# Attention gates and state space time steps: weights stationary in strips of output partitions, folded by a stacked identity

## The chip, the cores and the metric

The kernel runs on one core of a Trainium2 chip. The metric is the device time of one execution in microseconds; the median over several runs is compared.

## What is computed

One inference step of a two-layer decoder trunk, for 512 prompt tokens and 32 sample tokens (8 sequences of 4), 544 columns in all, in float32 with a model width of 1024. Layer 0 mixes tokens by native sparse attention, layer 1 by a Mamba-2 state space mixer; each is followed by a SwiGLU. The change touches two small projections of the normed activations:

```python
proj = h @ w_in                       # nsa_layer, h = rms_norm(x)
gate = jax.nn.sigmoid(gate.astype(jnp.float32)).reshape(b, t, 3, NSA_HEADS)
```

The last 48 columns of this projection are the attention gates, three for each of 16 heads, one for each branch of the attention. In the state space layer the last 32 columns of its input projection are the time steps of the 32 heads (with a bias and a softplus behind them).

## The kernel before

**Layout.** Activations lie transposed: hT holds 1024 features as 8 tiles (kt) of 128 partitions, 544 tokens along the free dimension. A product that fills a PSUM bank has 272 columns, half of the tokens. hT is the input times the norm's gain only; the factor 1/rms of each token (rstd, the same row in all partitions) comes in behind the products.

**Plain products.** All large projections are in units. A unit takes one 1 MB slot of weights and makes two output tiles of 544 columns by seven products of half size instead of eight (Winograd's form of Strassen's scheme). Each product is 4 matmuls of 128 x 128 weights and 272 columns (`product`, L346). In float32 a matmul leaves two records in the trace, so a unit is 28 matmuls and 56 records. ScalarE copies products 0 and 2 from PSUM (`copy_product`, L365), VectorE adds the others (`sum_products`, L373 to L389), GpSimd makes sums of the weight blocks (`weight_sums`, L396 to L405), VectorE makes sums of the moving blocks once per stage (`moving_sums`, L410 to L413, or L2528 to L2531 in the state space layer). Every one of these goes by semaphores; each engine works in the order in which the program was written. SP loads weight slots into a ring of four, each when the unit four places before has been used up.

**Norm.** ScalarE squares the tiles (L478); TensorE sums them with a matrix of ones in four strips of 32 output partitions (`pe_strips`, L497), ScalarE copies the four partial sums (`take_strips`, L483), TensorE adds them up with a full matrix of ones (L505), ScalarE takes the root (L487), VectorE inverts it (L470).

**Gates** (`p1_pe`, `p1_act`, `p1_dve`). The attention's input projection has ten units, u = 0 to 9. `gate_products` is called by TensorE at the start of u = 2. It first turns rstd from a row into columns, one per block of 128 tokens (five matmuls, L580), then multiplies with the activations as the stationary operand and 48 columns of weights as the moving one: five token blocks times 8 tiles, 40 matmuls (L584). The result has tokens as partitions. VectorE takes the columns of rstd with a minus sign at step 1 of u = 2 (L693, L694); ScalarE takes the exponential with that column as its scale at u = 3 (L670); VectorE completes the sigmoid at step 3 of u = 3 (L699, L700); TensorE spreads the sample tokens' gates to rows of heads at the start of u = 4 (L592).

**Time steps** (`p7_pe`, `p7_act`, `p7_dve`). Ahead of the twenty units of the state space input projection, TensorE multiplies the 32 columns of time step weights as the stationary operand, 8 tiles by 2 halves, 16 matmuls into partitions 0 to 31 of two banks (L2433). ScalarE copies them out (L2461). Only when they are done may VectorE make the sums of the moving blocks (L2528 to L2531), since the first sum overwrites half of hT; the third product of the first unit waits for these sums. The strips of squares for the norm stand between the second and the third product. At the end of the unit before, VectorE adds the residual (L2306) and scales the last tiles into hT (L465), and GpSimd makes the weight sums of the first unit meanwhile.

The two places in the code before, the first in `gate_products`, the second in `p7_pe`:

```python
for i in range(5):
    o, n = i * P, P if i < QT else NS
    for kt in range(KT):
        last = pe.matmul(ps[0:n, 6, 16 + i * 48:16 + (i + 1) * 48], hT[:, kt, o:o + n], wg[:, kt],
                         start=kt == 0, stop=kt == KT - 1)
...
for kt in range(KT):
    norm7.wait_scaled(pe, kt + 1)
    for h in range(2):
        last = pe.matmul(ps[0:SH, dt_bank + h, 0:HALF], w_dt[:, kt], hT[:, kt, h * HALF:(h + 1) * HALF],
                         start=kt == 0, stop=kt == KT - 1)
```

Of the kernel before, what the change touches and what calls it, by code (L numbers as in the profile page):

```python
# [13 lines left out]
F32 = mybir.dt.float32  # L14
# [5 lines left out]
P = 128  # L20
# [37 lines left out]
PAIRS = NB // 2  # L58

# [31 lines left out]
CONST_A, NA = columns([("ident", P), ("ones", P), ("window", 70), ("onecol", 7), ("eps", 1), ("qscale", KT)])  # L91
# [6 lines left out]
def const_a():  # L98
# [7 lines left out]
    c[:, CONST_A["eps"]] = EPS  # L106
    s = slopes()
# [73 lines left out]
def build(nc, t):  # L181
    ctx = ExitStack()
    with ctx:
        arena = ctx.enter_context(nc.sbuf_tensor("sbuf", [P, 52900], F32))
# [13 lines left out]
        def region(n):  # L198
            at = top[0]
            top[0] += n  # L200
            assert top[0] <= 52900, top[0]
            return arena[:, at:at + n]
# [245 lines left out]
        class Norm:  # L448
# [71 lines left out]
        rcol = region(8)  # L520
# [7 lines left out]
        g_mm, g_exp, g_done = [sem(f"gate_{n}") for n in (  # L528
            "products", "exp", "columns")]
# [39 lines left out]
        def p1_pe(pe):  # L569
            b11, _, b21, b22 = four_blocks(hT)  # L570
            wg = par[:, PAR["w_gate"]].rearrange("p (k c) -> p k c", k=KT)

            def gate_products():
                pe.wait_ge(n_r, 1)
                pe.wait_ge(par_in, 16)

                claim(pe, 6, in_ev, 10)
                for i in range(5):
                    o, n = i * P, P if i < QT else NS
                    last = pe.matmul(ps[0:n, 6, i:i + 1], rstd[0:1, o:o + n], ones[0:1, 0:1], start=True, stop=True)  # L580
                for i in range(5):
                    o, n = i * P, P if i < QT else NS
                    for kt in range(KT):
                        last = pe.matmul(ps[0:n, 6, 16 + i * 48:16 + (i + 1) * 48], hT[:, kt, o:o + n], wg[:, kt],  # L584
                                         start=kt == 0, stop=kt == KT - 1)
                last.then_inc(g_mm, 1)

            def gates_by_row():
                pe.wait_ge(g_done, 2)
# [28 lines left out]
            for u in range(10):  # L618
# [5 lines left out]
                if u == 2:  # L624
                    gate_products()
                if u == 4:
# [22 lines left out]
        def p1_act(act):  # L649
# [4 lines left out]
            for u in range(10):  # L654
# [10 lines left out]
                if u == 3:  # L665
                    act.wait_ge(g_mm, 1)
                    act.wait_ge(g_done, 1)
# [10 lines left out]
        def p1_dve(dve):  # L678
# [2833 lines left out]
```

## Time and profile before

| | |
|---|---|
| median of 3 runs | 2271.48 us (2270.11 to 2271.79) |
| span of the profiled execution | 2268.8 us |
| median less that span | 2.7 us |
| TensorE busy | 2153.3 us, 95% of the span, 11958 matmul records |
| TensorE weight loads busy | 1703.1 us, 75% |
| VectorE busy | 1340.2 us, 59% |
| ScalarE busy | 516.6 us, 23% |
| GpSimd busy | 801.5 us, 35% |
| moved by DMA | 236.59 MB, 104 GB/s over the span |

The span runs from the first to the last instruction of one profiled execution; a run's time holds some microseconds around it. The busy share of TensorE is an average over stages; whether time there sets the end is read from the chain of waits, which is followed back from the last instruction. In the page's table of forty slices the clock granted to TensorE is full in most; the second slice (57 to 113 us) shows 9 tenths, the first 8.

### The profile page before, as it was taken

Reading aid. Unit: us, or ns where it says so; the run is one execution under the profiler, and the core shown is the slowest. Engines: PE = TensorE matmul, PEld = TensorE weight load, DVE = VectorE, ACT = ScalarE, POOL = GpSimd, SP = SyncE. Lnnn points to the kernel's source line nnn. Section 1 sums busy time; section 2 is a strip of 40 time slices with the busy share of each in tenths; the row PEclk is TensorE's granted clock in tenths of the full one; section 3 lists DMA queues with packets and bytes.
Section 4 is the critical chain, followed back from the end, with each engine's and each line's share of the span. In section 5 each row is a group of like instructions: output and inputs, shape, how many; then the busy total and the mean of one; then the engine's idle time right before and its main releaser. Section 6 shows DMA issues by size and latency. Waiting matters only on the chain.

```text
span 2268.8 us, 33739 instructions
## 1 busy us (share of the span) xinstructions
PE 2153.3 (95%) x11958; PEld 1703.1 (75%) x11958; DVE 1340.2 (59%) x2172; ACT 516.6 (23%) x1195; POOL 801.5 (35%) x702
## 2 busy tenths in 40 slices
PE   8999999998897679999999999999998999999999
PEld 6867777887675458888888878888556778888887
DVE  4456878764884125645652258876898445556422
ACT  2112112113685212111100023232563011111000
POOL 3321000001211742534325235554694533434242
PEclk8999999997899789999999999999999999999999
DMA  4134352313112962622112222222241221122212
GB/s 174 66 121 143 112 158 75 103 59 112 63 39 83 331 259 75 223 94 92 75 52 102 76 94 75 77 92 81 95 174 68 112 75 75 75 86 89 77 60 83
DMA packets 87735, 236.59 MB, mean 104 GB/s; under 512 B 11441, under 2 KB 60722, under 8 KB 73234
## 3 DMA queue, kind: packets, MB, share of 16 engines
q1 hardware_dynamic: 66722, 191.97, 23.7%
q0 software_dynamic: 7024, 29.90, 3.9%
q10 hardware_dynamic: 13824, 12.59, 1.8%
q8 instruction: 96, 1.57, 0.3%
q14 instruction: 69, 0.57, 0.1%
HBM read 217.95 MB, written 23.73 MB: 107 GB/s over the span
## 4 chain that ended last, share of the span: by engine, by line
PE 72%; DVE 15%; ACT 3%; issue 3%; SPq 3%; ACTq 1%; DMA 1%; POOL 1%; DVEq 0%; POOLq 0%
PE ps L346 57%; PE ps L1022 3%; PE ps L1538 2%; PE ps L1551 2%; PE ps L1571 1%; SPq L1861 1%; ACTq L862 1%; DVE sbuf L2577 1%; PE ps L935 1%; SPq L862 1%; ACT ps L3001 1%; DVE sbuf L1179 1%; DVE sbuf L1170 1%; DVE sbuf L1178 1%; DVE sbuf L1176 1%
## 5 line engine op out<-in xcount | busy, mean ns | idle before, releaser
L346 PE MATMUL ps<-sbuf 128*128 128x272 f32 x6048 | 1402.0, 394 | 19.2 <-DMA sbuf<-w_nsa_in 8.5
L346 PEld LDWEIGHTS ps<-sbuf 128*128 128x128 f32 x6048 | 1149.4, 191 | 269.5 <-issue 17.2
L396 POOL TENSOR_TENSOR sbuf<-sbuf 128x512 f32<-128x512 f32 (+2 forms) x90 | 135.7, 1508 | 710.1 <-PE ps L346 451.2
L365 ACT ACTIVATE sbuf<-ps 128x272 f32<-128x272 f32 x180 | 71.6, 398 | 1067.9 <-PE ps L346 1039.7
L1022 PE MATMUL ps<-sbuf 128*128 128x256 f32 (+1 forms) x1280 | 297.7, 392 | 5.5 <-ACT sbuf L1100 2.9
L1022 PEld LDWEIGHTS ps<-sbuf 128*128 128x128 f32 x1280 | 243.3, 191 | 58.5 <-issue 8.2
L376 DVE TENSOR_TENSOR sbuf<-sbuf,ps 128x272 f32<-128x272 f32 x90 | 39.4, 438 | 230.7 <-PE ps L346 229.6
L405 POOL TENSOR_TENSOR sbuf<-sbuf 128x512 f32<-128x512 f32 (+2 forms) x90 | 141.9, 1577 | 7.7 <-PE ps L346 0.9
L402 POOL TENSOR_TENSOR sbuf<-sbuf 128x512 f32<-128x512 f32 (+2 forms) x90 | 137.1, 1524 | 12.3 <-DVE sbuf L413 5.3
L397 POOL TENSOR_TENSOR sbuf<-sbuf 128x512 f32<-128x512 f32 (+2 forms) x90 | 134.6, 1496 | 7.1
L384 DVE TENSOR_TENSOR sbuf<-sbuf,ps 128x272 f32<-128x272 f32 x90 | 39.4, 438 | 123.5 <-PE ps L346 122.8
L379 DVE TENSOR_TENSOR sbuf<-sbuf,ps 128x272 f32<-128x272 f32 x90 | 39.3, 437 | 120.1 <-PE ps L346 119.1
L387 DVE TENSOR_TENSOR sbuf<-sbuf 128x272 f32<-128x272 f32 x90 | 103.3, 1148 | 3.1
L373 DVE TENSOR_TENSOR sbuf<-sbuf,ps 128x272 f32<-128x272 f32 x90 | 39.4, 438 | 85.6 <-PE ps L346 69.7
L1779 POOL MEMSET sbuf<- 128x512 f32 x1 | 0.5, 524 | 240.9 <-DVE sbuf L1231 240.9
L2316 DVE TENSOR_TENSOR sbuf<-sbuf 128x544 f32<-128x544 f32 x84 | 79.0, 940 | 2.9
L1726 DVE CUSTOM_DVE_ANT_0 sbuf<-ps,sbuf 128x128 f32<-128x128 f32 (+3 forms) x128 | 56.7, 488 | 32.0 <-PE ps L1538 25.1
L1630 ACT ACTIVATE sbuf<-sbuf 128x128 f32<-128x128 f32 (+3 forms) x128 | 70.6, 559 | 3.4 <-DVE sbuf L1726 3.3
L2577 DVE SCALAR_TENSOR_TENSOR sbuf<-sbuf 128x568 f32<-128x568 f32 x72 | 58.4, 811 | 19.3 <-ACT sbuf L2476 16.9
L389 DVE TENSOR_TENSOR sbuf<-sbuf,ps 128x272 f32<-128x272 f32 x90 | 39.3, 437 | 37.1 <-PE ps L346 34.7
L1861 POOL DMA_DIRECT2D sbuf<-sel_k x64 | 35.3, 552 | 65.3 <-ACTq L249 54.4
L1638 ACT ACTIVATE sbuf<-ps 128x128 f32<-128x128 f32 (+3 forms) x128 | 49.3, 434 | 38.0 <-PE ps L1551 37.2
(374 smaller groups left out, 2254.7 us busy)
## 6 DMA issues: line engine op xcount, KB each, us to landing
sbuf<-w_gu SPq DMA_DIRECT2D x44, 1024.0 KB, 4.9
sbuf<-w_down SPq DMA_DIRECT2D x32, 704.0 KB, 5.5
sbuf<-cmp_pages SPq DMA_DIRECT2D x160, 128.0 KB, 2.4
sbuf<-w_ssd_in SPq DMA_DIRECT2D x20, 1024.0 KB, 4.8
sbuf<-cmp_pages ACTq DMA_DIRECT2D x96, 128.0 KB, 3.1
sbuf<-w_nsa_in SPq DMA_DIRECT2D x9, 1024.0 KB, 4.8
sbuf<-sel_k SPq DMA_DIRECT2D x64, 128.0 KB, 2.5
sbuf<-sel_v SPq DMA_DIRECT2D x64, 128.0 KB, 5.1
```

Of the source, the lines that this page charges most:

```text
L346: last = pe.matmul(ps[:, bank_of(u, j), 0:HALF], a[:, kt * P:(kt + 1) * P], b[:, kt], start=kt == 0, stop=kt == kts - 1)
L365: do(act.activation(dst, bank_in(u, j), ACT.Copy), f_copied)
L387: do(dve.tensor_tensor(c1[:, n1], c1[:, n1], p4, ALU.add))
L396: do(pool.tensor_tensor(sv[:, 0], a21, a22, ALU.add), f_sums)
L397: do(pool.tensor_tensor(sv[:, 1], sv[:, 0], a11, ALU.subtract), f_sums)
L402: do(pool.tensor_tensor(sv[:, 2], a11, a21, ALU.subtract), f_sums)
L405: do(pool.tensor_tensor(sv[:, 3], a12, sv[:, 1], ALU.subtract), f_sums)
L1022: last = pe.matmul(product_of(u, j, ht), w[:, kt * 256 + ht * P:kt * 256 + (ht + 1) * P], moving[:, kt], start=kt == 0, stop=kt == KT - 1)
L1630: act.activation(S_, S_, ACT.Exp, scale=-1.0, bias=low[:, 0, s % 3, x:x + 1], accum_out=low[:, 1, s % 3, x:x + 1]).then_inc(a_exp, 1)
L1861: sp.dma_start(dst[:, i:i + 1], src[bass.ds(page, 1)].rearrange("o p n -> p o n")).then_inc(unit_in[place(kind, b)], 16)
L2316: do(dve.tensor_tensor(c[:, x], c[:, x], rstd, ALU.mult), g_took if v % 2 == 0 else None)
L2577: do(dve.scalar_tensor_tensor(acc[:, x], raw[:, x, k:k + CONV], conv_w[:, c, k:k + 1], acc[:, x], ALU.mult, ALU.add), r_conv if k == 3 els ...
```

## The change

- The 8 tiles of gate weights become the stationary operand, 64 columns of the parameter table each (48 gates and 16 columns of whatever follows). Even tiles go to output partitions 0 to 63, odd ones to 64 to 127: two strips, each adding up four tiles, for each half of the tokens. That is 16 matmuls of 64 partitions and 272 columns (L583 of the changed kernel).
- VectorE multiplies both banks by rstd while it takes them from PSUM (L702), 128 x 544, and signals it (`gate_took`).
- At the start of u = 3 TensorE adds the two strips and turns the result to tokens as partitions with one matmul per token block: the taken sums are stationary, `fold2` (a 64-row identity cut to 48 columns, stacked twice) is moving, 48 columns (L593). Rows 48 to 63 of each strip meet zeros.
- The columns of rstd, their five matmuls and VectorE's two small instructions are gone; the exponential's scale is the constant -1.
- The time steps go to four strips of 32 output partitions, two turns of four tiles by two halves (L2444). The second turn waits for all eight scaled tiles. ScalarE takes all 128 partitions (L2480); two matmuls with `fold4` (an identity of 32 stacked four times) add the strips between the second and the third product of the first unit (L2451); ScalarE takes the result behind the unit's first product (L2508).
- `fold2` and `fold4` lengthen the constants by 80 columns; the arena grows from 52900 to 52980 columns.

```diff
-CONST_A, NA = columns([("ident", P), ("ones", P), ("window", 70), ("onecol", 7), ("eps", 1), ("qscale", KT)])
+CONST_A, NA = columns([("ident", P), ("ones", P), ("window", 70), ("onecol", 7), ("eps", 1), ("qscale", KT), ("fold2", 48), ("fold4", SH)])
...
+    c[:, CONST_A["fold2"]] = p[:, None] % HD == np.arange(48)[None]
+    c[:, CONST_A["fold4"]] = p[:, None] % SH == np.arange(SH)[None]
...
             def gate_products():
-                pe.wait_ge(n_r, 1)
+
                 pe.wait_ge(par_in, 16)
-
+                for h in range(2):
+                    claim(pe, 6 + h, gate_took, 1)
+                    for kt in range(KT):
+                        a = kt % 2
+                        last = pe.matmul(ps[a * HD:(a + 1) * HD, 6 + h, 0:HALF],
+                                         par[:, w_gate_at + kt * 48:w_gate_at + kt * 48 + HD],
+                                         hT[:, kt, h * HALF:(h + 1) * HALF], start=kt < 2, stop=kt >= KT - 2)
+                last.then_inc(g_mm, 1)
+
+            def gates_by_token():
+                pe.wait_ge(gate_took, 1)
                 claim(pe, 6, in_ev, 10)
                 for i in range(5):
                     o, n = i * P, P if i < QT else NS
-                    last = pe.matmul(ps[0:n, 6, i:i + 1], rstd[0:1, o:o + n], ones[0:1, 0:1], start=True, stop=True)
-                for i in range(5):
-                    o, n = i * P, P if i < QT else NS
-                    for kt in range(KT):
-                        last = pe.matmul(ps[0:n, 6, 16 + i * 48:16 + (i + 1) * 48], hT[:, kt, o:o + n], wg[:, kt],
-                                         start=kt == 0, stop=kt == KT - 1)
+                    last = pe.matmul(ps[0:n, 6, 16 + i * 48:16 + (i + 1) * 48], gate_sums[:, o:o + n], ca[:, CONST_A["fold2"]],
+                                     start=True, stop=True)
                 last.then_inc(g_mm, 1)
...
-                        do(act.activation(gates[0:n, i], ps[0:n, 6, 16 + i * 48:16 + (i + 1) * 48], ACT.Exp,
-                                          scale=rcol[0:n, i:i + 1]), g_exp)
+                        do(act.activation(gates[0:n, i], ps[0:n, 6, 16 + i * 48:16 + (i + 1) * 48], ACT.Exp, scale=-1.0), g_exp)
...
-            def gate_columns():
+            def take_gates():
                 dve.wait_ge(g_mm, 1)
-                do(dve.tensor_scalar(rcol[:, 0:QT], ps[:, 6, 0:QT], -1.0, None, ALU.mult))
-                do(dve.tensor_scalar(rcol[0:NS, QT:QT + 1], ps[0:NS, 6, QT:QT + 1], -1.0, None, ALU.mult), g_done)
+                do(dve.tensor_tensor(halves(gate_sums), pair_ap(3), halves(rstd), ALU.mult), gate_took)
...
-            for kt in range(KT):
-                norm7.wait_scaled(pe, kt + 1)
+                claim(pe, dt_bank + h, dt_took, 2)
+            for turn in range(KT // 4):
+                norm7.wait_scaled(pe, 4 * turn + 4)
                 for h in range(2):
-                    last = pe.matmul(ps[0:SH, dt_bank + h, 0:HALF], w_dt[:, kt], hT[:, kt, h * HALF:(h + 1) * HALF],
-                                     start=kt == 0, stop=kt == KT - 1)
+                    for q in range(4):
+                        kt = 4 * turn + q
+                        last = pe.matmul(ps[quarter(q), dt_bank + h, 0:HALF], w_dt[:, kt], hT[:, kt, h * HALF:(h + 1) * HALF],
+                                         start=turn == 0, stop=turn == KT // 4 - 1)
             last.then_inc(dt_mm, 1)
+
+            def dt_fold():
+                pe.wait_ge(dt_took, 1)
+                for h in range(2):
+                    last = pe.matmul(ps[0:SH, dt_bank + h, 0:HALF], ca[:, CONST_A["fold4"]],
+                                     dt_sums[:, h * HALF:(h + 1) * HALF], start=True, stop=True)
+                last.then_inc(dt_mm, 1)
...
-            do(act.activation(halves(dtT)[s32], ps[s32, dt_bank:dt_bank + 2, 0:HALF], ACT.Copy), dt_took)
+            do(act.activation(halves(dt_sums), ps[:, dt_bank:dt_bank + 2, 0:HALF], ACT.Copy), dt_took)
...
+                    act.wait_ge(dt_mm, 2)
+                    do(act.activation(halves(dtT)[s32], ps[s32, dt_bank:dt_bank + 2, 0:HALF], ACT.Copy), dt_took)
                     norm7.take_strips(act, do)
```

How TensorE's instructions move, first at the gates. The plain products are L346 before and L349 after, in units of 28. Before, from the end of u = 1 (the last of 44) to the spread of the gates at u = 4 (L592):

```order
L346 MATMUL ps<-sbuf 128x272 x44
L580 MATMUL ps<-sbuf 128x1 x4
L580 MATMUL ps<-sbuf 32x1
L584 MATMUL ps<-sbuf 128x48 x32
L584 MATMUL ps<-sbuf 32x48 x8
L346 MATMUL ps<-sbuf 128x272 x56
L592 MATMUL ps<-sbuf 128x48 x4
```

The same stretch after the change:

```order
L349 MATMUL ps<-sbuf 128x272 x44
L583 MATMUL ps<-sbuf 64x272 x16
L349 MATMUL ps<-sbuf 128x272 x28
L593 MATMUL ps<-sbuf 128x48 x4
L593 MATMUL ps<-sbuf 32x48
L349 MATMUL ps<-sbuf 128x272 x28
L601 MATMUL ps<-sbuf 128x48 x4
```

The 45 small matmuls ahead of u = 2 became 16 wider ones, and five stand ahead of u = 3 now.

Second, TensorE at the start of the state space projection, with what each waits for (semaphores by name; norm_scaled is the scaling, seven_moving_sums the sums of the moving blocks). Before, the last of the pairs of time step products and what follows:

```order
L2433 MATMUL ps<-sbuf 32x272 [waits norm_scaled]
L2433 MATMUL ps<-sbuf 32x272
L346 MATMUL ps<-sbuf 128x272 [waits seven_added,slot0_in]
L346 MATMUL ps<-sbuf 128x272 x3
L346 MATMUL ps<-sbuf 128x272 [waits seven_copied]
L346 MATMUL ps<-sbuf 128x272 x3
L497 MATMUL ps<-sbuf 32x272 [waits norm_squared,seven_added]
L497 MATMUL ps<-sbuf 32x272 x7
L497 MATMUL ps<-sbuf 32x272 [waits norm_squared]
L497 MATMUL ps<-sbuf 32x272 x7
L346 MATMUL ps<-sbuf 128x272 [waits seven_added,seven_moving_sums]
```

After, from the second turn of the time step products:

```order
L2444 MATMUL ps<-sbuf 32x272 [waits norm_scaled]
L2444 MATMUL ps<-sbuf 32x272 x7
L349 MATMUL ps<-sbuf 128x272 [waits seven_added,slot0_in]
L349 MATMUL ps<-sbuf 128x272 x3
L349 MATMUL ps<-sbuf 128x272 [waits seven_copied]
L349 MATMUL ps<-sbuf 128x272 x3
L2451 MATMUL ps<-sbuf 32x272 [waits dt_taken]
L2451 MATMUL ps<-sbuf 32x272
L500 MATMUL ps<-sbuf 32x272 [waits norm_squared,seven_added]
L500 MATMUL ps<-sbuf 32x272 x7
L500 MATMUL ps<-sbuf 32x272 [waits norm_squared]
L500 MATMUL ps<-sbuf 32x272 x7
```

The wait for scaled tiles stands in two places instead of eight, and two folds with a wait for ScalarE's copy stand ahead of the strips of squares.

## Rows read from the trace of the kernel before

**Rows 1.** The page's chain that ended last, by line, share of the span.
```profile
PE ps L346 57%; PE ps L1022 3%; PE ps L1538 2%; PE ps L1551 2%; PE ps L1571 1%; SPq L1861 1%; ACTq L862 1%; DVE sbuf L2577 1%; PE ps L935 1%; SPq L862 1%; ACT ps L3001 1%; DVE sbuf L1179 1%; DVE sbuf L1170 1%; DVE sbuf L1178 1%; DVE sbuf L1176 1%
```

**Rows 2.** Chain of waits, 0 to 70 us: start, us, what, records.
```profile
42.50 1.12 PE ps L580 x10
43.62 13.72 PE ps L584 x80
```

**Rows 3.** TensorE in order of time, 0 to 100 us: start, us, what.
```profile
22.12 20.38 PE L346 MATMUL ps<-sbuf 128*128 128x272 f32 x88
...
57.27 26.78 PE L346 MATMUL ps<-sbuf 128*128 128x272 f32 x112
84.95 1.06 PE L592 MATMUL ps<-sbuf 32*128 32x48 f32 x8 [0.90 <-issue]
```

**Rows 4.** The same for 1300 to 1360 us.
```profile
1319.23 7.52 PE L2433 MATMUL ps<-sbuf 128*32 128x272 f32 x32
1326.68 3.93 PE L346 MATMUL ps<-sbuf 128*128 128x272 f32 x16
1330.54 2.04 PE L497 MATMUL ps<-sbuf 128*32 128x272 f32 x32
1333.32 2.10 PE L346 MATMUL ps<-sbuf 128*128 128x272 f32 x8 [0.74 <-DVE sbuf L2531]
```

**Rows 5.** Timeline of VectorE, 1300 to 1360 us.
```profile
1321.93 0.50 DVE L465 TENSOR_SCALAR sbuf<-sbuf 128x544 f32<-128x544 f32 x1
1326.95 2.34 DVE L2528 TENSOR_TENSOR sbuf<-sbuf 128x1088 f32<-128x1088 f32 x1 [4.52 <-PE ps L2433]
1329.33 1.29 DVE L2529 TENSOR_TENSOR sbuf<-sbuf 128x1088 f32<-128x1088 f32 x1
```

**Rows 6.** Busy time by stretch: granted clock is the third number from the end.
```profile
44.00:45.00 1.00, 1.00 (x11) 1.00 (x11) 0.96 (x2) 0.00 (x0) 0.03 (x1) 1.00 0.97 410
47.00:48.00 1.00, 1.00 (x6) 1.00 (x7) 0.00 (x0) 0.00 (x0) 0.00 (x0) 0.50 0.00 0
59.00:60.00 1.00, 1.00 (x6) 0.80 (x6) 0.00 (x0) 0.00 (x0) 0.00 (x0) 1.00 0.00 0
681.70:683.50 1.80, 1.80 (x35) 1.63 (x30) 1.76 (x8) 1.74 (x5) 0.00 (x0) 1.00 0.00 0
1319.20:1326.70 7.50, 7.50 (x34) 3.46 (x33) 2.89 (x5) 1.31 (x2) 4.32 (x6) 1.00 0.17 49
```

**Rows 7.** Chain of waits, 100 to 1320 us.
```profile
148.25 1.06 PE ps L613 x8
...
681.72 1.75 PE ps L1571 x32
```

**Rows 8.** VectorE: L376 of u = 2 in the timeline.
```profile
65.78 0.44 DVE L376 TENSOR_TENSOR sbuf<-sbuf,ps 128x272 f32<-128x272 f32 x1 [2.88 <-PE ps L346]
```

**Rows 9.** VectorE groups by form: count, busy us, mean ns, idle before.
```profile
L723 DVE SCALAR_TENSOR_TENSOR sbuf<-sbuf,ps 128x544 f32<-128x544 f32 x4 | 3.1, 780 | 4.2 <-PE ps L613 4.2
```

**Rows 10.** Timeline of ScalarE, 1300 to 1360 us.
```profile
1326.85 0.61 ACT L2461 ACTIVATE sbuf<-ps 32x544 f32<-32x544 f32 x1 [4.20 <-PE ps L2433]
```

**Rows 11.** Timeline of GpSimd, 1300 to 1360 us; two more lie between.
```profile
1322.85 1.26 POOL L396 TENSOR_TENSOR sbuf<-sbuf 128x512 f32<-128x512 f32 x1
...
1326.88 1.27 POOL L405 TENSOR_TENSOR sbuf<-sbuf 128x512 f32<-128x512 f32 x1
```

**Rows 12.** Timeline of VectorE, 1755 to 1775 us.
```profile
1764.04 2.29 DVE L3278 TENSOR_TENSOR sbuf<-sbuf 128x544 f32<-128x544 f32 x1
1766.37 2.48 DVE L465 TENSOR_SCALAR sbuf<-sbuf 128x544 f32<-128x544 f32 x1
1768.88 2.75 DVE L3278 TENSOR_TENSOR sbuf<-sbuf 128x544 f32<-128x544 f32 x1
```

**Rows 13.** Timeline of GpSimd, 1755 to 1775 us.
```profile
1765.83 2.71 POOL L402 TENSOR_TENSOR sbuf<-sbuf 128x1024 f32<-128x1024 f32 x1
1768.62 2.43 POOL L405 TENSOR_TENSOR sbuf<-sbuf 128x1024 f32<-128x1024 f32 x1
```

More of the change, by code:

```diff
@@ L58 @@
 PAIRS = NB // 2
+ARENA = 52980
 def slopes():
@@ L200, in region @@
             top[0] += n
-            assert top[0] <= 52900, top[0]
+            assert top[0] <= ARENA, top[0]
             return arena[:, at:at + n]
@@ L519, in build @@
         rq = region(NT)
-        rcol = region(8)
+        gate_sums = rq
         head_pick = region(3 * HEADS).rearrange("p (b h) -> p b h", b=3)
@@ L527, in build @@
                                                      ("squared", "summed", "root", "rstd", "spread", "normed")]
-        g_mm, g_exp, g_done = [sem(f"gate_{n}") for n in (
-            "products", "exp", "columns")]
+        g_mm, gate_took, g_exp, g_done = [sem(f"gate_{n}") for n in (
+            "products", "sums_taken", "exp", "columns")]
         NORMED = [("q", kt) for kt in range(KT)] + [("ks", 0), ("ks", 1), ("kw", 0), ("kw", 1)]
@@ L570, in p1_pe @@
             b11, _, b21, b22 = four_blocks(hT)
-            wg = par[:, PAR["w_gate"]].rearrange("p (k c) -> p k c", k=KT)
+            w_gate_at = PAR["w_gate"].start
             def gate_products():
-                pe.wait_ge(n_r, 1)
                 pe.wait_ge(par_in, 16)
+                for h in range(2):
[8 more added lines that the diff above has]
+                pe.wait_ge(gate_took, 1)
                 claim(pe, 6, in_ev, 10)
@@ L625, in p1_pe @@
                     gate_products()
+                if u == 3:
+                    gates_by_token()
                 if u == 4:
@@ L702, in pick_heads @@
             def pick_heads():
-                dve.wait_ge(g_mm, 2)
+                dve.wait_ge(g_mm, 3)
                 for pr in range(PAIRS):
@@ L727, in at_step @@
                     if u == 2 and step == 1:
-                        gate_columns()
+                        take_gates()
                     if u == 3 and step == 3:
@@ L2358, in build @@
         dtT, acT, eacT, teT = [region(NT) for _ in range(4)]
+        dt_sums = eacT
         tok = region(QT * 3 * SH).rearrange("p (c w h) -> p c w h", c=QT, w=3)
@@ L2441, in p7_pe @@
                     if i == 0 and j == 2:
+                        dt_fold()
                         norm7.pe_strips(pe)
@@ L2508, in p7_act @@
                     finish(i - 1)
-            act.wait_ge(dt_mm, 2)
+            act.wait_ge(dt_mm, 3)
             turned = ps[:, STEP_BANK, 0:QT * 96].rearrange("p (c w h) -> p c w h", c=QT, w=3)
@@ L2534, in linear_dt @@
                 norm7.invert(dve, do)
-                dve.wait_ge(dt_took, 1)
+                dve.wait_ge(dt_took, 2)
                 do(dve.tensor_tensor(dtT[s32], dtT[s32], rstd[s32], ALU.mult), dt_v)
@@ L2583, in p7_dve @@
                     do(dve.tensor_tensor(teT[s32], teT[s32], dtT[s32], ALU.mult), dt_ready)
-            dve.wait_ge(dt_mm, 2)
+            dve.wait_ge(dt_mm, 3)
         DVE.append(p7_dve)
```

8 lines of the change are left out of this document (3 added, 5 removed).

## The prediction

> **What bounds the kernel now.** I read the page's chain of waits first: TensorE's plain products (L346) alone are 57% of the chain that ended last [rows 1]. So time taken off TensorE counts wherever TensorE waits for nothing, and nowhere else. The next question is whether the two pieces of work that the change rewrites lie in such places. For the attention gates the answer is plain: the merged chain over the first 70 us runs straight through the five row turns (L580) and the forty gate products (L584), 1.12 and 13.72 us with TensorE's own products before and behind them [rows 2]. The order of time on TensorE gives the borders: plain products up to 42.50, the gate block from there to 57.27, plain products again from 57.27 [rows 3]. For the time steps (L2433) it is less plain. TensorE works on them for 7.5 us, two products and the strips of squares follow, and then it stands 0.74 us until VectorE has finished the sums of the moving blocks, L2531 [rows 4]. VectorE starts those sums when the time step products are done (idle 4.52 us before L2528, until TensorE's L2433) [rows 5]. There two paths run from the end of the same block, TensorE's and VectorE's, and VectorE's ends last.
>
> The third view is the table of stretches with the granted clock [rows 6]. [...] Records per microsecond go from 11 to 6. In the time step block, with only 32 output columns but 272 moving ones, the clock is 1.00 throughout. So a part of the price of the gates is the clock, and some of it is paid by the plain products behind them: 88 records take 20.38 us before the block, 0.230 each without the tail, and the 112 after it take 26.78 instead of 25.9 [rows 3], 0.9 us too much.
>
> **The change, gates.** Removed: 14.8 us (42.50 to 57.27) and the 0.9 us behind, 15.7 in all. Added at the same place: 16 matmuls, that is 32 records, of 64 output partitions, alternating between two strips, 272 columns each. Alone each would take 0.230 us like a plain record, 7.4 us in all; in two strips that really overlap, 3.7. The nearest rows are two: L1571, at clock 1.00 [rows 6], 32 records of the same 128x64 weights with 128 columns in 1.75 us, which scaled by 272/128 is 3.7; and L613, 8 records of 64 partitions and 272 columns in 1.06 us, which is 4.2 for 32 and holds the change of tiling at both ends once per 8 records [rows 7]. I take 3.8, near L1571, since here the ends come once in 32.
>
> [...]
>
> Also added: five folds at the head of the third following unit (u = 3), ten records with the shape that the removed block had. At full clock that block ran 11 records in a microsecond, at half clock 6 [rows 6]: 0.9 or 1.7 us. They stand between dense products now, so I take 0.9. [...]
>
> What waits on it. VectorE gets one 128x544 product from PSUM in place of two small ones, at step 1 of u = 2. It takes about 0.78 us, as L723 does, and stands in front of L376, where VectorE idles 2.88 us for TensorE [rows 8, 9]: hidden; if that cover were gone it would cost 0.5. The folds wait for it, but most of a unit (12.9 us at 0.230 a record) lies between. ScalarE's five exponentials wait for the folds instead of the products; they stand behind squares that wait for VectorE. TensorE's 0.90 us wait ahead of L592 [rows 3] stays, because the sigmoids still start behind a product of u = 3. The weights of later units are asked for when earlier ones are used up, so these requests, and the page loads that SP issues behind them, move forward with TensorE. The constants grow by 80 columns, 40 KB; they are due only at 15 us, and nothing is put in for them.
>
> **The change, time steps.** The sixteen matmuls now go to four strips, a pattern that the squares use: L497, 32 records in 2.04 us [rows 4], 0.064 each. The first eight can start at 1319.23. The second eight wait for the last scaled tile, VectorE's L465, which ends at 1321.93 + 0.50 = 1322.43 [rows 5]. So TensorE goes on with its products at 1323.5 instead of 1326.68, 3.2 us earlier. It then does the two products (3.86), the two folds in a single strip (4 records at 0.235, 0.9), the strips of squares (2.0) and is ready at 1330.3. The fold waits for a ScalarE copy of 0.61 us that starts when the block ends, behind 4.20 us of idleness [rows 10], and is done before 1325: hidden.
>
> VectorE's path is longer. It starts about 1323.8. Alone, the four sums would take 4 x 1.32 = 5.3 us and end at 1329.1. But GpSimd makes its four weight sums from 1322.85 to 1328.15 [rows 11], and before the change VectorE met only the last of them: L2528 took 2.34 us where its equal L2529 took 1.29 [rows 5], ending 1.14 behind GpSimd's L405. How it goes when both have several instructions is seen at 1764 us [rows 12, 13]: they alternate. L465, 0.50 us alone, waits out GpSimd's L402 and takes 2.48; L402 itself had waited for L3278 to end at 1766.33 and ended 2.21 later. A blocked instruction thus ends after its own length less about 0.2 us behind the other. By that, VectorE's four sums end at 1325.25, 1327.45, 1329.65 and 1331.85, with GpSimd's L397, L402 and L405 between them. TensorE goes on at 1331.95 instead of 1333.32. **1.3 us saved** (bounds: 3.0, when TensorE's own path sets the end; 0 when each meeting costs half a microsecond more). The second copy of the folded rows, 0.6 us, falls into the 2.0 us of the strips of squares ahead of the copy L483.
>
> **Sum.** 10.9 + 1.3 = 12.2 us, from a span of 2268.8 to 2256.6. The median of the runs, 2271.48, is 2.7 above that span, so the median comes out at **2259.3 us**. The rest of the program is moved forward unchanged; stages in which the clock falls in gaps of TensorE can come out differently by 1 or 2 us either way.
>
> **The rivals.**
> - *Clock stays low through the gates.* For it: the clock fell with TensorE busy. Against it: 272 moving columns, and the time steps held 1.00 with fewer output columns [rows 6]. [...] Chance 0.08.
> - *The two strips don't overlap* (the change doesn't do what it says). For it: records stand in order. Against it: L1571 and L613 [rows 7]. The products take 7.4, the sum is 3.6 smaller: 2262.9. Chance 0.05.
> - *GpSimd doesn't come between VectorE's sums.* 1.7 more is saved: 2257.6. Against it: [rows 12, 13]. Chance 0.08.
> - *The gain of the gates is taken back by page loads* in the compression stage. For it: VectorE and TensorE wait for pages there. Against it: SP issues them behind waits on TensorE's work. Only the 1.3 stays: 2270.2. Chance 0.04.
> - *Slower.* [...] Chance 0.03.
>
> **How the numbers follow.** The forecast has 0.72. My range goes from 2255.5 (no meeting with GpSimd, and 2 us from the later stages) to 2265.0 (half clock in the gates). A measurement of this kernel tells about 0.2%, 4.5 us, from no change. The first three rivals and the forecast are faster by more than that, 0.93; the fourth is within it, 0.04; the last slower, 0.03.
>
> **What would show it.** In the profile after: the gate products as a block of about 3.8 us from 42.4 at clock 1.00; the next plain products at about 46.2; ten fold records in about 0.9 us; u = 2 and 3 in 12.9 us each. At the time steps: a gap of about 2 us between two halves of 1 us each; VectorE's sums each 2.2 us apart; TensorE waiting about 1.6 us for L2531's successor. The prediction is wrong if the gate block takes over 5 us, if the clock shows 0.50 in it, or if the compression stage starts less than 10 us earlier than it did.

## The result and the profile after

| | before | after |
|---|---|---|
| median of the measured executions, us | 2271.36 (2267.10 to 2275.57) | 2257.36 (2249.57 to 2260.32 and one at 2304.27) |
| ratio with its 95% interval | 1 | 0.9925 (0.9908 to 0.9942) |
| span of the profiled execution, us | 2268.8 | 2249.7 |

One execution of the changed kernel, at 2304.27 us, was in a slower state (mean granted clock 0.936 instead of 0.971 to 0.975) and stands outside the comparison. The ratio, 17.0 us saved (13.2 to 20.9) where 12.2 were forecast, puts the change at 0.9925 x 2271.48 = 2254.4 us. The kernel is faster, as said; the size lies 1.1 us below the low end of the range. The question for the experiments is where the other 5 us come from.

The page of the changed kernel, busy time first, then the granted clock in tenths over 40 slices of the span:

```profile
PE 2130.2 (95%) x11914; PEld 1684.8 (75%) x11914; DVE 1342.8 (60%) x2171; ACT 517.0 (23%) x1196; POOL 805.8 (36%) x702
...
PEclk9999999998898789999999999999999999999999
```

TensorE is busy 95% of the span, and the clock is at 0.8 or 0.7 in five of the slices 10 to 15, the compression and selection of the attention, which the change doesn't touch. The first of the changed places is the gates. TensorE in order of time, from u = 0 to the spread of the gates (start, us, what, records, idle before):

```profile
18.91 3.72 PE L349 MATMUL ps<-sbuf 128*128 128x272 f32 x8 [2.32 <-DVE sbuf L415]
...
43.69 3.89 PE L583 MATMUL ps<-sbuf 128*64 128x272 f32 x32
47.51 13.13 PE L349 MATMUL ps<-sbuf 128*128 128x272 f32 x56
60.48 1.19 PE L593 MATMUL ps<-sbuf 128*128 128x48 f32 x10
...
75.62 1.06 PE L601 MATMUL ps<-sbuf 32*128 32x48 f32 x8 [0.89 <-issue]
```

The gate block (L583) is now 3.82 us, from 43.69 to 47.51, where L584 and its row turns ran from 42.50 to 57.27 [rows 3]. Ten fold records (L593) take 1.11 us. The units behind them are 13.0 us each. The spread of the gates (L601) starts at 75.62 with the same 0.89 us wait, where L592 started at 84.95 [rows 3]: 9.3 us earlier. The first row matters for the reading: in u = 0 the granted clock was 0.50 from 18.90 to 21.90 in this execution, and eight products took 3.72 us. That piece is untouched by the change. From their start to the next instruction they took 3.55 us, and 1.92 in another execution of the same kernel (e1), at a clock of 1.00, so the fall cost 1.6 us here; in the profile of before the clock in these 3 us was 1.00. Measured from its own first instruction the gate piece is cleaner. Before, the first row turn stands here:

```profile
42.43 1.20 PE L580 MATMUL ps<-sbuf 1*128 1x1 f32 x10
```

From there to the spread (84.95) it is 42.52 us, and from L583 to the spread it is 31.93: the gates save 10.6 us. The stretches of the block, of the folds and of the pages later on (length, then busy time and instructions of TensorE, its weight loads, VectorE, ScalarE and GpSimd, then the granted clock, the DMA share and GB/s):

```profile
43.70:47.50 3.80, 3.80 (x33) 2.20 (x32) 2.84 (x4) 0.00 (x0) 1.52 (x2) 1.00 0.65 259
60.50:61.50 1.00, 1.00 (x11) 0.95 (x9) 0.97 (x2) 0.00 (x0) 0.92 (x2) 1.00 0.61 197
500.00:690.00 190.00, 175.91 (x1471) 129.95 (x1471) 136.52 (x485) 123.74 (x390) 32.91 (x47) 0.91 0.20 64
```

Block and folds run at clock 1.00; the 0.50 of [rows 6] is gone. The second place is the time steps, again TensorE in order of time:

```profile
1302.97 1.12 PE L2444 MATMUL ps<-sbuf 128*32 128x272 f32 x16
1306.23 1.12 PE L2444 MATMUL ps<-sbuf 128*32 128x272 f32 x16 [2.14 <-DVE sbuf L468]
1307.29 3.93 PE L349 MATMUL ps<-sbuf 128*128 128x272 f32 x16
...
1315.89 2.10 PE L349 MATMUL ps<-sbuf 128*128 128x272 f32 x8 [1.80 <-DVE sbuf L2552]
```

The block of 7.52 us [rows 4] has become two halves of 1.12 us (L2444) with a gap of 2.14 us for the last scaled tiles, and the third product (L349 at 1315.89) starts 12.92 us after the block's start; before it was 14.09 (1319.23 to 1333.32, [rows 4]). TensorE now waits 1.80 us for VectorE. VectorE's timeline, and behind it GpSimd's:

```profile
1307.59 1.42 DVE L2549 TENSOR_TENSOR sbuf<-sbuf 128x1088 f32<-128x1088 f32 x1 [1.41 <-PE ps L2444]
1309.05 2.24 DVE L2550 TENSOR_TENSOR sbuf<-sbuf 128x1088 f32<-128x1088 f32 x1
1311.32 2.24 DVE L2551 TENSOR_TENSOR sbuf<-sbuf 128x1088 f32<-128x1088 f32 x1
1313.60 2.24 DVE L2552 TENSOR_TENSOR sbuf<-sbuf 128x1088 f32<-128x1088 f32 x1
```

```profile
1306.60 1.27 POOL L399 TENSOR_TENSOR sbuf<-sbuf 128x512 f32<-128x512 f32 x1
1307.94 2.19 POOL L400 TENSOR_TENSOR sbuf<-sbuf 128x512 f32<-128x512 f32 x1
1310.22 2.20 POOL L405 TENSOR_TENSOR sbuf<-sbuf 128x512 f32<-128x512 f32 x1
```

They take turns: a sum that took 1.29 us [rows 5] takes 2.24 in all three places after the first, and GpSimd's 1.27 us additions take 2.19. The starts are 2.27 to 2.28 us apart on both engines; the two lengths alone, 1.29 and 1.27, make 2.56, so a pair overlaps by 0.3 us.

### The profile page after: what moved, and what is told of

Same layout as the page of the kernel before. It is cut to its first block, busy times and chain, and to the rows that moved or that the text cites. A ratio compares the mean times of both kernels' runs of the same rounds, so it can differ in the third digit from the quotient of the medians.

```text
span 2249.7 us, 33651 instructions
## 1 busy us (share of the span) xinstructions
PE 2130.2 (95%) x11914; PEld 1684.8 (75%) x11914; DVE 1342.8 (60%) x2171; ACT 517.0 (23%) x1196; POOL 805.8 (36%) x702
## 4 chain that ended last, share of the span: by engine, by line
PE 75%; DVE 14%; SPq 3%; issue 3%; ACT 2%; DMA 1%; POOL 1%; ACTq 0%; DVEq 0%; POOLq 0%
PE ps L349 58%; PE ps L1030 6%; PE ps L1546 2%; PE ps L1559 2%; PE ps L1579 1%; SPq L1869 1%; DVE sbuf L2598 1%; SPq L870 1%; PE ps L943 1%; PE ps L1434 1%; ACT ps L3022 1%; PE ps L1960 1%; DVE sbuf L1178 1%; DVE sbuf L1187 1%; DVE sbuf L1186 1%
## 5 line engine op out<-in xcount | busy, mean ns | idle before, releaser
L349 PE MATMUL ps<-sbuf 128*128 128x272 f32 x6048 | 1401.0, 394 | 20.7 <-DMA sbuf<-w_nsa_in 8.1
L349 PEld LDWEIGHTS ps<-sbuf 128*128 128x128 f32 x6048 | 1148.0, 190 | 271.1 <-issue 17.8
L405 POOL TENSOR_TENSOR sbuf<-sbuf 128x512 f32<-128x512 f32 (+2 forms) x90 | 138.7, 1541 | 12.2 <-DVE sbuf L416 5.3
L376 DVE TENSOR_TENSOR sbuf<-sbuf,ps 128x272 f32<-128x272 f32 x90 | 39.4, 438 | 74.1 <-PE ps L349 58.2
```

The costliest lines, as they stand in the source:

```text
L349: last = pe.matmul(ps[:, bank_of(u, j), 0:HALF], a[:, kt * P:(kt + 1) * P], b[:, kt], start=kt == 0, stop=kt == kts - 1)
L405: do(pool.tensor_tensor(sv[:, 2], a11, a21, ALU.subtract), f_sums)
```

## The experiments

All figures of A to D are from profiled executions. A is the start of the spread of the gates, so it holds the gates; B runs from there to the start of the time step block, C from there to the third product, D from there to the end. Neither B nor D holds an instruction that the change touches. "Lost" is the sum over stretches of 2 us of one less the granted clock; the last stretch reaches past the end of the span, which adds up to 1 us.

| kernel | A | B | C | D | span | lost |
|---|---|---|---|---|---|---|
| before | 84.95 | 1234.3 | 14.09 | 935.5 | 2268.8 | 69.6 |
| before again (e2) | 86.61 | 1234.0 | 14.09 | 933.4 | 2268.1 | 65.0 |
| after | 75.62 | 1227.4 | 12.92 | 933.8 | 2249.7 | 57.4 |
| after again (e1) | 74.11 | 1230.8 | 13.15 | 938.2 | 2256.3 | 65.1 |
| after, third (e11) | 75.74 | 1236.3 | 13.12 | 941.5 | 2266.7 | 78.3 |
| gates only (e3) | 75.59 | 1230.7 | 14.11 | 935.7 | 2256.1 | 63.2 |
| time steps only (e4) | 85.00 | 1231.4 | 12.93 | 939.9 | 2269.2 | 71.3 |
| one strip (e5) | 78.38 | 1226.1 | 13.33 | 937.8 | 2255.6 | 62.6 |
| 48 columns, spread (e6) | 80.04 | 1240.1 | 14.09 | 939.8 | 2274.0 | 76.0 |
| GpSimd late (e7) | 76.04 | 1230.7 | 12.61 | 938.2 | 2257.5 | 67.9 |
| padded (e8) | 85.51 | 1234.1 | 12.92 | 936.0 | 2268.6 | 67.5 |
| second half between (e9) | 74.54 | 1228.3 | 12.92 | 937.4 | 2253.2 | 61.2 |
| second half between, again (e12) | 74.23 | 1237.1 | 12.93 | 937.5 | 2261.8 | 69.3 |
| all together (e10) | 87.71 | 1219.8 | 10.07 | 936.4 | 2254.0 | 69.0 |

In e10 the spread stands one unit later, so about 13.0 us that are in B elsewhere are in A there.

The spans of the first two profiles, before and after, are 19.1 us apart: 9.3 in A, 6.9 in B, 1.2 in C and 1.7 in D. So 8.6 us of it lie in stages that the change doesn't touch. The traces say of what kind they are. Taken stage by stage, without the rounding of the stretches, B lost 56.3 us before and 52.9 after, D 5.8 and 2.7: 6.5 of the 8.6 are granted clock. The same holds over the 13 profiles without e10: B goes from 1226.1 to 1240.1 us with a loss of 52.9 to 64.9, but B less its loss only from 1173 to 1181; D goes from 933.4 to 941.5 with a loss of 2.5 to 11.1, and D less its loss from 927 to 931.

**The change and the kernel before, run again.** No edit. Two theories stand against each other from here on. Theory A is chance: the granted clock in the later stages (0.86 between 500 and 850 us in the first profile of before, 0.87 in that of after) differs from one execution to the next, and over many the change saves 12 to 15 us. Theory B is that the earlier arrival itself makes those stages faster, and the change saves 17 us or more.

> The changed kernel once more, unaltered. [...]

> The kernel before, unaltered, one look. [...]

> The changed kernel a third time, beside the one with additions. [...]

Measured, for e1 and e11: 0.9946 (0.9926 to 0.9966) and 0.9937 (0.9915 to 0.9960), that is 12.3 and 14.3 us saved, as theory A said, with single executions of e1 12 us apart and losses of 65.1 and 78.3 us where the first profile had 57.4. The kernel before moves too: outside A, e2 lost about 6 us less than the first profile of before. The profiled executions of the changed kernel have A and C equal to within 1.6 and 0.2 us, and B from 1227.4 to 1236.3 and D from 933.8 to 941.5. The stretch from 500 to 690 us in the third profile:

```profile
500.00:690.00 190.00, 177.51 (x1413) 133.52 (x1411) 132.15 (x473) 118.89 (x378) 32.77 (x47) 0.87 0.20 64
```

Beside the same window in the first profile, busy time of TensorE rises from 175.91 to 177.51 us for 58 fewer records, at a clock of 0.87 instead of 0.91. The 17 executions of the change in the three measurements (without the one at 2304.27) have a mean of 2258.2 us with a standard deviation of 5.4, the 58 of the kernel before 2272.7 with 3.6. Their difference is 14.5 us with a standard error of 1.4. So the first 17.0 was at the favourable edge, partly luck: the pooled value puts the change at 2257.0 us, inside the forecast range. The 12.2 lies 1.7 standard errors below it.

**One half of the change at a time.** e3 keeps the gates of the change and the old time steps (the first diff), e4 the reverse.

```diff
-            for turn in range(KT // 4):
-                norm7.wait_scaled(pe, 4 * turn + 4)
...
+            for kt in range(KT):
+                norm7.wait_scaled(pe, kt + 1)
                 for h in range(2):
+                    last = pe.matmul(ps[0:SH, dt_bank + h, 0:HALF], w_dt[:, kt], hT[:, kt, h * HALF:(h + 1) * HALF],
+                                     start=kt == 0, stop=kt == KT - 1)
```

> The gates as in the change, the time steps as before. Theory of the prediction: the gates alone save 10.9 us, so 2260.5; TensorE's block takes 3.8 us at clock 1.00, the folds 1.1, the first product of u = 3 starts 10.5 us earlier. Theory B: 15 us or more, since the later stages see nearly the same shift.

> The time steps as in the change, the gates as before. Prediction: 1.2 to 1.3 us, too little to tell in the times; in the profile TensorE goes on with the third product of the first unit 14.0 to 14.1 us after the start of the time step block less 1.2 (12.9 us), VectorE's four sums 2.2 us apart. Rival: 3 us, if GpSimd did not come between. The clock falls in the gate block as before.

Measured: 0.9956 (0.9941 to 0.9971), 10.0 us saved, for the gates, which is against theory B (15 us or more); 0.9998 (0.9981 to 1.0014), 0.5 us, for the time steps. TensorE in order of time in the kernel with the new gates only, at both places:

```profile
43.65 3.89 PE L583 MATMUL ps<-sbuf 128*64 128x272 f32 x32
...
75.59 1.06 PE L601 MATMUL ps<-sbuf 32*128 32x48 f32 x8 [0.90 <-issue]
```

```profile
1306.29 7.52 PE L2441 MATMUL ps<-sbuf 128*32 128x272 f32 x32
...
1320.40 2.10 PE L349 MATMUL ps<-sbuf 128*128 128x272 f32 x8 [0.75 <-DVE sbuf L2539]
```

and in the one with the new time steps only:

```profile
1316.39 1.12 PE L2439 MATMUL ps<-sbuf 128*32 128x272 f32 x16
...
1329.32 2.10 PE L349 MATMUL ps<-sbuf 128*128 128x272 f32 x8 [1.81 <-DVE sbuf L2547]
```

The old block is back at 7.52 us with its wait of 0.75 in the first, and C is 12.93 in the second. Each part gives in its own place what it gives in the whole: by these landmarks they add up. 1.2 us of time steps can't be seen in the total, which is known to 3 or 4 us.

**One strip instead of two.** The fold takes 64 rows then.

```diff
-                        last = pe.matmul(ps[a * HD:(a + 1) * HD, 6 + h, 0:HALF],
+                        last = pe.matmul(ps[0:HD, 6 + h, 0:HALF],
...
-                                         hT[:, kt, h * HALF:(h + 1) * HALF], start=kt < 2, stop=kt >= KT - 2)
+                                         hT[:, kt, h * HALF:(h + 1) * HALF], start=kt == 0, stop=kt == KT - 1)
```

> The changed kernel with the 16 gate products all in the first strip (partitions 0 to 63, eight tiles added up in one place) and the fold over 64 partitions. Theory that the strips overlap: the block takes 7.4 us (32 records at 0.23) instead of 3.8, and the third unit's products begin 3.6 us later against the start of the block. Rival, that the strips bring nothing and the saving is the wider moving side alone: 3.8 us as in the change.

TensorE in order of time:

```profile
42.59 7.55 PE L582 MATMUL ps<-sbuf 128*64 128x272 f32 x32
...
78.38 1.06 PE L600 MATMUL ps<-sbuf 32*128 32x48 f32 x8 [0.90 <-issue]
```

The same 32 records take 7.48 us (42.59 to 50.07) in one strip and 3.82 in two (43.69 to 47.51 above). The factor is 1.96, so the strips do overlap. From the block to the spread it is 35.79 us, so one strip still saves 6.7 us of the 10.6; the second strip brings the rest. The 7.48 us are hardly less than the 7.6 that the old products take when they keep the clock (next experiment). So what the exchange of operands brings by itself is above all the kept clock (1.00 in this block, 0.50 in most of the old one), and not shorter work. The one execution had 2257.28 us, inside the spread of the change's own, so the total can't show this.

**The old products, spread out.** The 48-column products of the kernel before, in five blocks of 16 records after products of unit u = 2; the row turns stand ahead. What each computes is unchanged.

```diff
+            def gate_block(i):
+                o, n = i * P, P if i < QT else NS
+                for kt in range(KT):
+                    last = pe.matmul(ps[0:n, 6, 16 + i * 48:16 + (i + 1) * 48], hT[:, kt, o:o + n], wg[:, kt],
+                                     start=kt == 0, stop=kt == KT - 1)
...
+                    if u == 2 and j >= 1 and j <= 5:
+                        gate_block(j - 1)
```

> The kernel before with its forty 48-column gate products, in the old form, cut into five blocks of eight and put between the products of u = 2 (the columns of the inverse root go to another bank so that VectorE can take them meanwhile). Theory that half of what the gates cost was the clock and not the shape: every block of 16 records takes 1.5 us at clock 1.00, no fall to 0.50 between 43 and 70 us, and u = 2 with the gates takes 12.9 + 7.3 + 1.1 = 21.3 us where before it was 14.8 + 13.8; 7 us saved. Rival, that the shape alone sets the price: 13.7 us for the forty as before and nothing saved.

TensorE in order of time, and the stretch of the five blocks:

```profile
45.01 2.10 PE L346 MATMUL ps<-sbuf 128*128 128x272 f32 x8
46.95 1.88 PE L587 MATMUL ps<-sbuf 128*128 128x48 f32 x16
48.66 2.06 PE L346 MATMUL ps<-sbuf 128*128 128x272 f32 x8
...
61.55 0.87 PE L587 MATMUL ps<-sbuf 128*32 128x48 f32 x16
...
80.04 1.06 PE L596 MATMUL ps<-sbuf 32*128 32x48 f32 x8 [0.89 <-issue]
```

```profile
45.00:62.30 17.30, 17.30 (x122) 15.38 (x120) 3.38 (x7) 2.11 (x4) 0.99 (x2) 1.00 0.10 42
```

The clock stays 1.00 over all of it, where the same records in one block took it to 0.50 [rows 6]. The four full blocks take 1.71 us each to the next product and the last 0.79: 7.6 us, against 13.72 for L584 [rows 2]. A block of 1.5 us was expected, and 7 us saved. From the first row turn (L581, at 43.88) to the spread it is 36.16 us, 6.4 less than before, and the times give 0.9972 (0.9958 to 0.9987), also 6.4 us (3.0 to 9.5). (A is only 4.9 us smaller because in this execution, too, the clock fell in u = 0, to 0.50 from 19.90 to 21.90.) So about six tenths of the 10.6 us that the change takes off the gates were the price of the clock, and they can be had without new arithmetic. What it is in the one long block that takes the clock down, the number of records in a row or their share of weight loads, isn't shown.

**GpSimd's sums later.** In the changed kernel GpSimd makes its first two weight sums and then waits, before the last two, until VectorE has made its four sums of the moving blocks.

```diff
-                weight_sums(pool, do, pair_slot(s), sums7(i), None if i in (0, LATE) else U_SSD_IN + i - 1)
+                weight_sums(pool, do, pair_slot(s), sums7(i), None if i in (0, LATE) else U_SSD_IN + i - 1,
+                            (lambda: pool.wait_ge(f_turns, TURNS_BEFORE["ssd_in"] + 4)) if i == 0 else None)
```

> The changed kernel; GpSimd's last two weight sums of the first state space unit wait until VectorE's sums of the moving blocks are made. Theory that their meeting takes back most of the time steps' gain: VectorE's second sum still takes 2.2 us, the third and fourth 1.3 each, TensorE goes on with the third product 11.3 us after the start of the time step block instead of 12.9, so 1.7 us off the changed kernel. Rival, that TensorE's own path (folds and strips) is the bound: no more than 0.3.

TensorE, VectorE and GpSimd in order of time:

```profile
1306.69 1.12 PE L2444 MATMUL ps<-sbuf 128*32 128x272 f32 x16
1309.95 2.04 PE L2444 MATMUL ps<-sbuf 128*32 128x272 f32 x16 [2.14 <-DVE sbuf L468]
1311.92 4.58 PE L349 MATMUL ps<-sbuf 128*128 128x272 f32 x16
...
1319.30 2.10 PE L349 MATMUL ps<-sbuf 128*128 128x272 f32 x8
```

```profile
1312.23 1.85 DVE L2549 TENSOR_TENSOR sbuf<-sbuf 128x1088 f32<-128x1088 f32 x1 [2.33 <-PE ps L2444]
1314.11 1.29 DVE L2550 TENSOR_TENSOR sbuf<-sbuf 128x1088 f32<-128x1088 f32 x1
```

```profile
1318.20 1.27 POOL L405 TENSOR_TENSOR sbuf<-sbuf 128x512 f32<-128x512 f32 x1 [5.27 <-DVE sbuf L2552]
```

VectorE's first sum meets GpSimd's second one and takes 1.85 us; alone, its sums take 1.29 us instead of 2.24. The meeting of the two engines is the whole of the difference. The wait ahead of the third product is gone, yet C is 12.61 where 11.3 were expected: behind the gap of 2.14 us the clock was 0.50 (from 1310.69 to 1312.69), the second half took 2.04 us instead of 1.12 and the two products behind it 4.58 instead of 3.93. Now that TensorE's own path sets the end, these 1.6 us count (1.3 of them show in C). The time, 0.9936 (0.9917 to 0.9955), can't be told from the change's.

**The old length put back.** 24 matmuls whose results nobody reads, ahead of the gate block, put everything behind it back to where it was. If the extra microseconds came from the later stages meeting their transfers sooner, they would go with it.

```diff
+                pe.wait_ge(n_rt, whole(0))
+                for x in range(24):
+                    pe.matmul(ps[:, 6 + x % 2, 0:HALF], ca[:, 0:P], hT[:, x % KT, 0:HALF], start=True, stop=True)
```

> The changed kernel with 24 plain matmuls (128 x 128 weights, 272 columns, results thrown away) ahead of the gate products: 48 records at 0.23, 11.0 us at full clock. It puts everything behind the gates back to the old place without the fall of the clock. [...] Theory B (the place in time decides): clearly more than 11 us, and the stretches of the kernel before.

TensorE in order of time:

```profile
42.48 11.16 PE L581 MATMUL ps<-sbuf 128*128 128x272 f32 x48
53.57 3.89 PE L586 MATMUL ps<-sbuf 128*64 128x272 f32 x32
...
85.51 1.06 PE L604 MATMUL ps<-sbuf 32*128 32x48 f32 x8 [0.90 <-issue]
```

The padding is 11.09 us and A is 85.51. The time is 1.0000 (0.9988 to 1.0012): all of the gain goes with the length put back. The landmarks against before say nearly that (0.6 us more in A, 1.2 less in C). A gain of more than 3 us that is independent of where the stages start is excluded by this. But theory A is not confirmed either: by it the kernel would stand at about 2268 us, the pooled 2257.0 and the padding, and the ratio puts it at 2271.5. Against the pooled 14.5 us of the change the padding costs 14.6 us (standard error 1.7), 3.5 more than its length. Nearly all of that is granted clock: the mean clocks of the executions give a loss of 67.0 us for this kernel and 63.8 for the change. At two standard errors this may be chance, or a price of the later start (theory B); the run doesn't tell them apart.

**The second half of the time steps behind the first product.** TensorE has work in the 2.14 us gap.

```diff
+            dt_turn(0)
...
+                    if i == 0 and j == 1:
+                        dt_turn(1)
```

> The changed kernel with the second half of the time step products behind the first plain product of the unit (which needs only the tiles that are scaled already), so that TensorE has no 2.1 us gap waiting for VectorE's last tile. Theory that the gap is what lets the clock fall there (seen in three of the six kernels with the strips so far, 1.7 us each, in none with the old form): TensorE stays busy but for some 0.4 us, the clock stays 1.00 to the third product. The third product itself starts 12.9 us after the block's start as in the change, since VectorE's sums set it. Rival: the clock falls all the same.

> A second look at the second half behind the first plain product: the clock stays 1.00 around it again, if the gap is what lets it fall.

TensorE in order of time in the first of the two executions, and the third product in the second:

```profile
1307.16 2.10 PE L349 MATMUL ps<-sbuf 128*128 128x272 f32 x8
...
1315.76 3.79 PE L349 MATMUL ps<-sbuf 128*128 128x272 f32 x8 [3.64 <-DVE sbuf L2556]
```

```profile
1324.29 3.64 PE L349 MATMUL ps<-sbuf 128*128 128x272 f32 x8 [3.65 <-DVE sbuf L2556]
```

The gap is gone, and in both executions the second half takes 1.12 us and the clock stays at 1.00 up to the wait for the third product, as expected. C is 12.92 and 12.93, the same as before the edit: VectorE's path ends where it did, and TensorE's time is now idle in one piece of 3.64 us. Both times the clock was 0.50 behind it (from 1316.84 to 1318.84 in e9, from 1325.36 to 1327.36 in e12), and the third product took 3.79 and 3.64 us instead of 2.10, so this version pays after C what it doesn't pay in it.

**All together.** e9's order, GpSimd's wait (ahead of its second addition), and the spread of the gates one unit later, where the sigmoids are done.

```diff
-                if u == 4:
+                if u == 5:
...
-                    if u == 4 and step == 1:
+                    if u == 5 and step == 1:
...
+                    if i == 0 and j == 1:
+                        dt_turn(1)
...
+                            early=(lambda: pool.wait_ge(f_turns, TURNS_BEFORE["ssd_in"] + 4)) if i == 0 else None)
```

> The changed kernel with three additions: the second half of the time step products behind the first plain product; GpSimd's last three weight sums behind VectorE's sums of the moving blocks; the spread of the sample gates one unit later (u = 5). Expected in the profile: the third product 10.1 us after the time step block's start (12.9 in the change, 14.1 before), VectorE's sums 1.3 to 1.4 us each, TensorE's wait of 0.9 us ahead of the spread gone. In all 3.7 us off the changed kernel, 0.5 more where the clock doesn't fall: ratio to before 0.992 to 0.994. Rival, that GpSimd's sums are now late for the fourth product: TensorE waits there, up to 2 us back.

TensorE, VectorE and GpSimd in order of time:

```profile
1307.49 1.12 PE L2446 MATMUL ps<-sbuf 128*32 128x272 f32 x16
...
1317.56 2.10 PE L349 MATMUL ps<-sbuf 128*128 128x272 f32 x8 [0.79 <-DVE sbuf L2558]
```

```profile
1313.57 1.29 DVE L2556 TENSOR_TENSOR sbuf<-sbuf 128x1088 f32<-128x1088 f32 x1
1314.89 1.29 DVE L2557 TENSOR_TENSOR sbuf<-sbuf 128x1088 f32<-128x1088 f32 x1
```

```profile
1311.12 1.27 POOL L399 TENSOR_TENSOR sbuf<-sbuf 128x512 f32<-128x512 f32 x1
1317.65 1.27 POOL L402 TENSOR_TENSOR sbuf<-sbuf 128x512 f32<-128x512 f32 x1 [5.26 <-DVE sbuf L2558]
```

C is 10.07 us (1307.49 to 1317.56), VectorE's last three sums are 1.29 (three times 0.95 us less, which is the 2.85 by which C is shorter), the idle piece ahead of the third product is 0.79, and that product takes 2.10 us at a clock of 1.00. The wait of 0.89 ahead of the spread is gone as well. The rival, a wait of TensorE at the fourth product, didn't come: behind the third it works on without a gap. By the landmarks this is 2.9 us off C and 1.1 off the way from the gate block to the spread (43.83 us, of which 12.97 are the added unit). The times are 0.9927 (0.9906 to 0.9948), against 0.9937 of the change measured beside it (e11): 2.3 us apart, in the expected direction and inside both intervals. Whether it beats the change on the clock stays open.

## Why the prediction was right in its parts and off in its size

- *The gates, 10.9 us saved.* Right: 10.6 from the first instruction of the gates to the spread, 42.52 us against 31.93, and 31.92 to 31.94 in e1, e3 and e11 too. A itself went from 84.95 to 74.11 in the execution in which u = 0 kept its clock (e1). The 10.9 is 15.7 removed less 4.8 added: the block, the folds and 0.1 for changes of tiling. No run shows that 0.1 by itself, it was the author's estimate; the block of 3.8 us was 3.82 at clock 1.00, and the folds of 0.9 us were 1.11, which takes up the 0.1 and 0.1 more. The measured 3.82 us is a factor of 1.96 for two strips (e5).
- *The tail behind the block.* Right: the plain products paid 0.9 us at low clock (0.50 at 57 to 58 us, 0.55 at 58 to 59), and they don't now: behind the block the clock is 1.00. e6 shows why the block was so dear: at full clock these records needed 7.6 us, not 13.7.
- *The time steps, 1.3 us saved.* Right: 14.09 to 12.92 is 1.2. The alternation of VectorE and GpSimd was read from 1764 us [rows 12, 13] and came nearly as worked out: the first sum took 1.42 us and the three behind it 2.24 each, where the prediction had all four 2.2 apart. The wait of 1.80 us was forecast as 1.6.
- *What would show it.* All signs came but one: the compression stage started 9.3 us earlier and not 10, because the clock fell to 0.50 in u = 0, in a piece outside the change (in e1 it was 1.00 there, and the stage started 10.8 us earlier). As a sign it was badly chosen, since it counted this piece too.
- *The rivals.* Clock low in the gates, strips not overlapping, pages taking the gain back and the slower case are all excluded, by the 1.00 of the block, by e5, by the 10.0 us of e3 and by the time itself. GpSimd staying out of the way didn't happen; e7 and e10 had to force it.
- *The step that failed* is the last sentence of the sum: that stages in which the clock falls in gaps "can come out differently by 1 or 2 us either way". The term was put in with the wrong size. Between the two first profiles the untouched stages, B and D, differ by 8.6 us, 6.5 of it granted clock. Three executions of the changed kernel differ by 9 us in B and by 8 in D, and its executions scatter with a standard deviation of 5.4 us. The range had the same fault. Its high end stands on half clock in the gates, an estimate of 5.4 us saved instead of 10.9; no run shows the changed gates at half clock, they ran at 1.00 in the changed kernel's profiles. Its low end, 3.8 us below the forecast, adds up 1.7 for GpSimd and 2 for the later stages and holds nothing for the measurement, though the prediction itself puts that at 4.5 us; a ratio from five executions against six is known to nearly 4 us. The spread could have been seen as a risk: the stretch at 500 to 690 us has 14 us of idle TensorE and a clock of 0.89 before the change, and the three executions shown of before, 1.7 us apart, told less than they seemed to.
- *What stays open.* The pooled 14.5 us is 2.3 above the forecast with a standard error of 1.4. It may be nothing, or a little that the untouched stages give when they start earlier. The padding (e8), 3.5 us dearer than its length, leans to the second. In the profiles it is hardly seen: the nine profiled executions with A up to 80.04 (e10 aside) have a mean B of 1231.9, the four with A of 85 to 87 of 1233.4, both within a scatter of 4 to 5. No run decides at that size.

## What to carry to other kernels

Price a block of narrow products at the clock that TensorE is granted in it, and look whether splitting the block keeps the clock, before the arithmetic is rewritten: here that alone gave 6.4 of 10.6 us. A sum over the contraction in two strips of output partitions with a stacked identity behind it cost half the time of one strip here, 3.82 us against 7.48, and five short folds of 1.11 us. Where a product's inputs come from VectorE, look at its path and its meeting with GpSimd first: they set the end here, and more work for TensorE in the gap only moved its idle time (1.80 us at the third product in the change, 3.64 in e9, C 12.92 in both). And where the granted clock differs from one execution to the next (three of the changed kernel lost 57.4, 65.1 and 78.3 us by it), a program differs from itself by more than a small edit brings: judge the edit by landmarks around it, and the total by many executions.

## What the runs showed that was not expected

- The same 48-column products, at the same clock before them, keep 1.00 in blocks of 16 records between plain products and fall to 0.50 within one block of 80 [rows 6], in e2 (0.50 at 48 to 49 us) and e4 (0.50 at 46 to 47 us) as in the first profile; TensorE is busy throughout in both.
- Two thin halves with 2.14 us of idleness between them lose the clock in some executions and not in others: it was 0.50 for 2 to 3 us from the second half on in four of the seven profiled ones (e1, e5, e7, e11) and 1.00 in the other three (the first profile after, e4, e8), and 1.00 in the four with the old form of the block. In the execution e1, with 0.50 from 1308.91 to 1311.91:

```profile
1308.18 1.48 PE L2444 MATMUL ps<-sbuf 128*32 128x272 f32 x16 [2.14 <-DVE sbuf L468]
1309.58 5.22 PE L349 MATMUL ps<-sbuf 128*128 128x272 f32 x16
...
1318.06 2.10 PE L349 MATMUL ps<-sbuf 128*128 128x272 f32 x8 [0.38 <-DVE sbuf L2552]
```

The second half took 1.48 instead of 1.12 us and two products 5.22 instead of 3.93, 1.7 us in all; the wait behind them fell from 1.80 to 0.38 us, so C rose by 0.2 only. The slack of VectorE's path pays for it. Behind one idle piece of 3.64 us the clock was 0.50 for 2 us in both executions that had it (e9, e12).
- VectorE and GpSimd, each with a queue of additions on SBUF operands, take strict turns: 2.24 and 2.19 us per instruction, against 1.29 and 1.27 alone. A pair takes 2.27 us side by side and would take 2.56 one after the other, so little overlaps, and the engine on the path pays for the other's turn.
